# Decode attention over a window cache: pieces of four sequences at a time, in turn over four groups of output partitions

**Profile.** How to read it: one execution, slowest core, us unless ns; L and a number is a source line. 1 busy time by engine, 2 the same in 40 slices (tenths; PEclk the granted TensorE clock), 3 DMA queues, 4 the chain that set the end, 5 groups by cost and what they waited for, 6 DMA issues and landing times. The chain is left out here.

```text
span 3634.0 us, 54589 instructions
## 1 busy us (share of the span) xinstructions
PE 3381.6 (93%) x20435; PEld 2046.0 (56%) x20435; DVE 2581.0 (71%) x5334; ACT 1309.6 (36%) x2581; POOL 1028.2 (28%) x1074
## 2 busy tenths in 40 slices
PE   7999998869899988799999999997899999999997
PEld 4668664246546654465655555554455555555554
DVE  4222443145442369999999999996888888888887
ACT  3000343132120012367767677663222222222222
POOL 0000000000000000488999989993111111111110
PEclk9999889977799999999999999999999999999998
DMA  3220933542342235478887788879877887788874
GB/s 140 93 98 24 344 120 147 194 163 93 108 161 74 74 125 190 147 249 279 285 291 263 275 279 283 289 257 377 345 289 285 298 299 294 285 298 297 295 283 155
DMA packets 213104, 803.41 MB, mean 221 GB/s; under 512 B 33824, under 2 KB 92320, under 8 KB 169088
## 3 DMA queue, kind: packets, MB, share of 16 engines
q1 hardware_dynamic: 176000, 531.81, 40.5%
q0 software_dynamic: 36864, 268.45, 21.0%
HBM read 665.19 MB, written 201.98 MB: 239 GB/s over the span
## 5 line engine op out<-in xcount | busy, mean ns | idle before, releaser
L1670 PE MATMUL psum<-arena 128*128 128x400 f16 x6144 | 1095.8, 336 | 53.8 <-DVE arena L1718 53.4
L2027 PE MATMUL psum<-arena 128*128 128x400 f16 x6144 | 1049.6, 332 | 27.9 <-DVE arena L2073 27.9
L1670 PEld LDWEIGHTS psum<-arena 128*128 128x128 f16 x6144 | 597.0, 99 | 481.0 <-DVE arena L1718 62.6
L2027 PEld LDWEIGHTS psum<-arena 128*128 128x128 f16 x6144 | 596.5, 97 | 481.0 <-DVE arena L2073 28.3
L1642 POOL TENSOR_SCALAR arena<-arena 128x128 f16<-128x128 f16 x800 | 712.2, 904 | 54.1 <-DVEq L1848 26.3
L116 POOL DMA_INDIRECT arena<-in_experts,arena x256 | 304.1, 1188 | 1176.1 <-DVE arena L149 1079.3
L135 ACT ACTIVATE arena<-arena 128x1 f32<-128x1 f32 x256 | 51.6, 202 | 932.8 <-DVE arena L128 932.7
L149 DVE SCALAR_TENSOR_TENSOR arena<-arena 128x1024 f32<-128x1024 f32 x256 | 331.8, 1296 | 18.6 <-issue 2.8
L2080 DVE TENSOR_TENSOR arena<-arena,psum 128x800 f32<-128x800 f32 x256 | 252.0, 984 | 108.2 <-PE psum L2027 108.2
L128 DVE CUSTOM_DVE_ANT_0 arena<-arena 128x1024 f32<-128x1024 f32 x256 | 311.3, 1219 | 16.2 <-DMA arena<-in_experts,arena 15.3
L1899 ACT ACTIVATE arena<-arena 128x128 f16<-128x128 f16 x800 | 245.1, 388 | 88.9 <-DVE arena L1856 88.7
(11 more groups left out here) (230 smaller groups left out, 3741.1 us busy)
## 6 DMA issues: line engine op xcount, KB each, us to landing
arena<-in_u_feat SPq DMA_DIRECT2D x128, 512.0 KB, 6.7
arena<-in_experts SPq DMA_DIRECT2D x128, 512.0 KB, 5.3
scratch_acts<-arena SPq DMA_DIRECT2D x128, 400.0 KB, 4.1
arena<-scratch_gates SPq DMA_DIRECT2D x32, 1600.0 KB, 7.7
arena<-scratch_acts SPq DMA_DIRECT2D x128, 400.0 KB, 6.7
scratch_gates<-arena SPq DMA_DIRECT2D x48, 1024.0 KB, 6.8
out_k_win_sample<-in_cache_k SPq DMA_DIRECT2D x32, 1022.0 KB, 21.7
out_v_win_sample<-in_cache_v SPq DMA_DIRECT2D x32, 1022.0 KB, 21.2
```

Of the source, the lines that this page charges most:

```text
L1670: last = pe.matmul(psum[:, 2 * p + k, 0:SLD], w[:, s, q, :], xs[:, q, k * SLD:(k + 1) * SLD], start=q == 0 and w is u_hi and xs is x_hi, s ...
L2027: last = pe.matmul(psum[:, 2 * (n % BANKS) + i, 0:SLD], w[:, s, k, q * P:(q + 1) * P], hs[:, s, k, i * SLD:(i + 1) * SLD], start=k == 0 an ...
```

**Timings so far.**

| | us |
|---|---|
| three runs | 3616.18, 3620.8 (median), 3634.34 |
| span of the profiled execution | 3634.0 |
| start of `attend_sample` (its first load) | 595.16 |
| start of the next stage (its first load) | 735.81 |
| length of the stage between them | 140.65 |

**Computes.**

```python
def dilated_branch_sample(q, kk, vv, dil, steps, n_buf):
    # query i (buffer index n_buf+i) reads keys at n_buf+i-j*dil, j = 0..steps
    ...
    s = jnp.einsum('bthd,btjhd->bthj', q, kg, preferred_element_type=jnp.float32)
    s = jnp.where(valid[None, :, None, :], s, -jnp.inf)
    m = jnp.max(s, axis=-1)
    p = jnp.exp(s - m[..., None])
    l = jnp.sum(p, axis=-1)
    acc = jnp.einsum('bthj,btjhd->bthd', p, vg.astype(jnp.float32))
    return m, l, acc

def attention_sample(q, k, v, cache_k, cache_v):
    kk = jnp.concatenate([cache_k.astype(k.dtype), k], axis=1)
    vv = jnp.concatenate([cache_v.astype(v.dtype), v], axis=1)
    parts = [dilated_branch_sample(q, kk, vv, d, w // d, n_buf) for (w, d) in ATT_BRANCHES]
    out = combine_branches(parts).astype(q.dtype)
    ...
```

**Change tried.** The loads no longer bring one sequence each. A piece of keys is now one chunk of 128 features for the four sequences of a round (`keys_feat[n]`, n = 4 r + q, still 1792 KB); a piece of values is one block of 128 positions for four sequences (`vals_tok[n]`, n = 7 r + k, 1024 KB). There are four key buffers in place of two and six value buffers, which lie on the memory of the key buffers. PE takes a piece and multiplies the four sequences in turn, each into its own 32 output partitions. The products of the new tokens come at the end of a round. New semaphores say that a round's scores (`scored`) and values (`out_ready`) are done.

```diff
-        keys = [at(word, 4, NKEY), at(F0, 4, NKEY)]
-        vals = [at(word + 4 * NKEY, KT, 512), at(F0 + 4 * NKEY, KT, 512)]
+        CHUNK = ROUND * NKEY
+        homes = (word, F0)
+        keys = [at(homes[i // 2] + i % 2 * CHUNK, ROUND, NKEY) for i in range(4)]
+        vals = [at(homes[i // 3] + i % 3 * ROUND * 512, ROUND, 512) for i in range(6)]
...
-            def load_keys(b):
-                if b >= 2:
-                    sp.wait_ge(keys_used, b - 1)
-                sp.dma_start(keys[b % 2], x["keys_feat"][b]).then_inc(keys_loaded[b % 2], 16)
-
-            def load_vals(b):
-                if b >= 2:
-                    sp.wait_ge(vals_used, b - 1)
-                sp.dma_start(vals[b % 2], x["vals_tok"][b]).then_inc(vals_loaded[b % 2], 16)
+            def load_keys(n):
+
+                if n >= 4:
+                    sp.wait_ge(keys_used, n - 3)
+                sp.dma_start(keys[n % 4], x["keys_feat"][n]).then_inc(keys_loaded[n % 4], 16)
+
+            def load_vals(n):
+                if n < 6:
+                    sp.wait_ge(keys_used, 6 if n < 3 else 8)
+                else:
+                    sp.wait_ge(vals_used, n - 5)
+                sp.dma_start(vals[n % 6], x["vals_tok"][n]).then_inc(vals_loaded[n % 6], 16)
...
-            def scores(b):
-                rows = slice(32 * (b % ROUND), 32 * (b % ROUND) + 32)
-                bank = 2 * (b // ROUND)
-                pe.wait_ge(keys_loaded[b % 2], 16 * (b // 2 + 1))
-                for (k0, k1, where) in ((0, 512, bank), (512, NKEY, bank + 1)):
-                    for q in range(4):
-                        pe.matmul(psum[rows, where, 0:k1 - k0], q_apart[:, q, b, :], keys[b % 2][:, q, k0:k1],
-                                  start=q == 0, stop=q == 3)
+            def scores(r):
+
                 for q in range(4):
-                    last = pe.matmul(psum[rows, bank + 1, NKEY - 512:NCOL - 512], q_apart[:, q, b, :], k_new[:, q, :],
-                                     start=q == 0, stop=q == 3)
-                last.then_inc(keys_used, 1)
+                    pe.wait_ge(keys_loaded[q], 16 * (r + 1))
+                    for (k0, k1, bank) in ((0, 512, 2 * r), (512, NKEY, 2 * r + 1)):
+                        for b in range(ROUND):
+                            last = pe.matmul(psum[32 * b:32 * b + 32, bank, 0:k1 - k0],
+                                             q_apart[:, q, ROUND * r + b, :], keys[q][:, b, k0:k1],
+                                             start=q == 0, stop=q == 3)
+                    last.then_inc(keys_used, 1)
...
-            def values(b):
-                r, col = b // ROUND, 32 * (b % ROUND)
+            def values(r):
                 pe.wait_ge(turn_copied, 2 * r + 2)
-                pe.wait_ge(vals_loaded[b % 2], 16 * (b // 2 + 1))
-
-                out = psum[col:col + 32, 6 + r, :]
                 for k in range(KT):
-                    pe.matmul(out, turned[:, k, col:col + 32], vals[b % 2][:, k, :], start=k == 0, stop=False)
-                last = pe.matmul(out, turned[0:NS, KT, col:col + 32], m["v"][0:NS, TT, :], start=False, stop=True)
-                last.then_inc(vals_used, 1)
+                    n = KT * r + k
+                    pe.wait_ge(vals_loaded[n % 6], 16 * (n // 6 + 1))
+                    for b in range(ROUND):
+                        last = pe.matmul(psum[32 * b:32 * b + 32, 6 + r, :], turned[:, k, 32 * b:32 * b + 32],
+                                         vals[n % 6][:, b, :], start=k == 0, stop=False)
+                    last.then_inc(vals_used, 1)
+                for b in range(ROUND):
+                    last = pe.matmul(psum[32 * b:32 * b + 32, 6 + r, :], turned[0:NS, KT, 32 * b:32 * b + 32],
+                                     m["v"][0:NS, TT, :], start=False, stop=True)
+                last.then_inc(out_ready, 1)
```

More of the change, by code:

```diff
@@ L971, in attend_sample @@
         word += 8
-        keys = [at(word, 4, NKEY), at(F0, 4, NKEY)]
-        vals = [at(word + 4 * NKEY, KT, 512), at(F0 + 4 * NKEY, KT, 512)]
-        assert word + 4 * NKEY + KT * 512 <= WORDS
+        CHUNK = ROUND * NKEY
+        homes = (word, F0)
+        keys = [at(homes[i // 2] + i % 2 * CHUNK, ROUND, NKEY) for i in range(4)]
+        vals = [at(homes[i // 3] + i % 3 * ROUND * 512, ROUND, 512) for i in range(6)]
+        assert word + 2 * CHUNK <= WORDS and 3 * ROUND * 512 <= 2 * CHUNK
         f, k, silus = feat[:, FHF, :, :], mix[:, 4:8, :], (feat[:, FHQ, :, :], feat[:, FHG, :, :])
-        word = F0 + 4 * NKEY + KT * 512
+        word = F0 + 2 * CHUNK
         resets = at(word, T); word += T
@@ L986, in attend_sample @@
         constants_loaded = sem("sample_constants_loaded")
-        keys_loaded = [sem(f"keys_loaded{i}") for i in range(2)]
-        vals_loaded = [sem(f"vals_loaded{i}") for i in range(2)]
+        keys_loaded = [sem(f"keys_loaded{i}") for i in range(4)]
+        vals_loaded = [sem(f"vals_loaded{i}") for i in range(6)]
         zeroed = sem("q_zeroed")
@@ L992, in attend_sample @@
         vals_used = sem("vals_used")
+        scored = sem("sample_scored")
+        out_ready = sem("sample_out_ready")
         max_ready = sem("sample_max_ready")
@@ L1005, in _ @@
             sp.dma_start(bias, x["bias_sample"]).then_inc(constants_loaded, 16)
-            def load_keys(b):
-                if b >= 2:
-                    sp.wait_ge(keys_used, b - 1)
-                sp.dma_start(keys[b % 2], x["keys_feat"][b]).then_inc(keys_loaded[b % 2], 16)
-            def load_vals(b):
-                if b >= 2:
-                    sp.wait_ge(vals_used, b - 1)
-                sp.dma_start(vals[b % 2], x["vals_tok"][b]).then_inc(vals_loaded[b % 2], 16)
+            def load_keys(n):
[8 more added lines that the diff above has]
+                sp.dma_start(vals[n % 6], x["vals_tok"][n]).then_inc(vals_loaded[n % 6], 16)
             load_keys(0)
+            load_keys(1)
             sp.wait_ge(new_ready, 9)
+            load_keys(2)
             sp.dma_start(logits, x["lb_logits"]).then_inc(constants_loaded, 16)
             sp.dma_start(resets, x["resets"]).then_inc(constants_loaded, 16)
[L1021 to L1029, removed]
+            for n in range(3, 8):
+                load_keys(n)
+            for n in range(2 * KT):
+                load_vals(n)
         @block.gpsimd
@@ L1037, in _ @@
         def _(pe):
-            def scores(b):
-                rows = slice(32 * (b % ROUND), 32 * (b % ROUND) + 32)
-                bank = 2 * (b // ROUND)
-                pe.wait_ge(keys_loaded[b % 2], 16 * (b // 2 + 1))
-                for (k0, k1, where) in ((0, 512, bank), (512, NKEY, bank + 1)):
-                    for q in range(4):
-                        pe.matmul(psum[rows, where, 0:k1 - k0], q_apart[:, q, b, :], keys[b % 2][:, q, k0:k1],
-                                  start=q == 0, stop=q == 3)
-                for q in range(4):
-                    last = pe.matmul(psum[rows, bank + 1, NKEY - 512:NCOL - 512], q_apart[:, q, b, :], k_new[:, q, :],
-                                     start=q == 0, stop=q == 3)
-                last.then_inc(keys_used, 1)
+            def scores(r):
+                for q in range(4):
+                    pe.wait_ge(keys_loaded[q], 16 * (r + 1))
[5 more added lines that the diff above has]
+                    last.then_inc(keys_used, 1)
+                for q in range(4):
+                    for b in range(ROUND):
+                        last = pe.matmul(psum[32 * b:32 * b + 32, 2 * r + 1, NKEY - 512:NCOL - 512],
+                                         q_apart[:, q, ROUND * r + b, :], k_new[:, q, :], start=q == 0, stop=q == 3)
+                last.then_inc(scored, 1)
             def turn(r):
@@ L1078, in _ @@
             pe.wait_ge(new_ready, 9)
-            for b in range(SB):
-                scores(b)
+            for r in range(2):
+                scores(r)
             for r in range(2):
                 turn(r)
-                for b in range(ROUND * r, ROUND * r + ROUND):
-                    values(b)
+                values(r)
                 turn_out(r)
@@ L1139, in write_out @@
             def write_out(r):
-                dve.wait_ge(vals_used, ROUND * r + ROUND)
+                dve.wait_ge(out_ready, r + 1)
                 if r >= 1:
@@ L2221 @@
         **hgrn_constants(),
-        "keys_feat": ck[:, key_positions()].transpose(0, 2, 1).reshape(SB, 4, P, NKEY).transpose(0, 2, 1, 3),
-        "vals_tok": cv[:, key_positions()].reshape(SB, NKEY // P, P, 512).transpose(0, 2, 1, 3),
+        "keys_feat": ck[:, key_positions()].transpose(0, 2, 1).reshape(2, 4, 4, P, NKEY).transpose(0, 2, 3, 1, 4)
+                     .reshape(8, P, 4, NKEY),
+        "vals_tok": cv[:, key_positions()].reshape(2, 4, NKEY // P, P, 512).transpose(0, 2, 3, 1, 4)
+                    .reshape(2 * NKEY // P, P, 4, 512),
         "lb_logits": a["hgrn_lb_logits"].reshape(2, G, P).transpose(2, 0, 1),
```

4 lines of the change are left out of this document (2 added, 2 removed).

**After the run.** New time over old: 0.9836, so faster.

| | before | after |
|---|---|---|
| median, us | 3627.6 (four runs, 3616.2 to 3638.3) | 3574.6 (four runs, 3559.0 to 3576.6) |
| span of the profiled execution | 3634.0 | 3572.4 |
| length of `attend_sample` | 140.65 | 82.64 |

The ratio after to before is 0.9836, with a 95% interval of 0.9804 to 0.9869; of 3627.6 us that is 59.5 us, between 47.5 and 71.1. The two medians, of four runs each, lie 53.0 us apart. The forecast was 59 us saved and 3562 us (3552 to 3587). In the profiled executions the stage gave 58.0 of the 61.6 us between the spans; the other 3.6 lie in later stages, which the change does not touch: from the stage's end to the end of the span it is 2898.2 us before and 2894.5 after, and 2891 to 2900 over the kernels of this study. The stage itself begins between 578 and 599 us, though nothing ahead of it differs in most of them.

What follows compares the result with a forecast made beforehand. Loads were taken as the bound of attend_sample: the last value piece lands at 670.5, the stage ends at 677 in place of 735.8, 59 us saved. 3620.8 - 59 = 3562 us, range 3552 to 3587.

Steps and rivals of the forecast that it cites:

- The mechanism: In attend_sample, groups side by side on PE and a queue that never empties make loads the bound: 59 us saved, chance 0.84.
- Groups side by side: On PE, matmuls of different output groups overlap: with four at once, 1.5 us a key piece and 0.86 a value piece, high clock.
- The rival of one group at a time: In attend_sample, groups take turns and PE is the bound: stage ends at 722, saving 14 us, time 3607; chance 0.07.
- The rival of two at a time at the low clock: On PE, 6.0 us a key piece and 3.4 a value piece: stage ends about 718, time 3603; chance 0.05.
- The slower rival, an emptied PE: Each of 160 group changes empties PE: stage ends 45 us later than before, time 3666; chance 0.04.
- Loads: In attend_sample, keys load at 428 GB/s, values at 424, the queue never empty; half the value loads alone would cost 16 us.
- Landings: In attend_sample, PE starts on keys at 604.3, the last key piece lands at 635.8, the last value piece at 670.5.
- Decays, softmax, gates: DVE's and ACT's chain in attend_sample starts 8.6 us later because the constants land later, and this costs nothing.
- The two covers: Time in hand before PE needs results: 5.0 us for the first probabilities, 4.6 us for ACT's second copy of transposed probabilities.
- The first transposes: On PE, they start at the last scores' end, about 638; values start at 640.0, the second round's at 658.7.
- The end: From the last value piece to the next stage's first load: stage ends at 676.1 (clock high) or 678.5 (low), 677 taken.
- From the stage to the median: The stage's 59 us saving, taken from the runs' median of 3620.8, gives 3562.

Runs made afterwards that it cites:

- e8: Kernel after, but all sequences of all key and value pieces write one group (new tokens' products keep four): stage 120.51 us, ratio to before 0.9942.
- e3: Kernel after, but at most two loads of a kind under way, the four groups kept: stage 112.32 us, ratio to before 0.9936.
- e4: Kernel before, its pieces and PE order kept, with four buffers of each kind and all keys issued ahead of the values: stage 127.02 us, ratio to before 0.9951.
- e7: Kernel after, loading only two of the four sequences of each value piece: stage 71.00 us, ratio to before 0.9820.
- e2: Kernel after, with two output groups in each piece and the other two in the next: stage 83.97 us, ratio to before 0.9850.
- e5: Kernel after, with its first two key pieces loaded in the stage before and the bias moved behind them: stage 75.87 us, ratio to before 0.9822.
- after, again: Kernel after, unchanged, run a second time: stage 82.91 us, median 3574.0 us, ratio to before 0.9830.
- e1: Kernel after, but the four sequences of a piece write one group, which changes from piece to piece: stage 92.53 us, ratio to before 0.9861.

**Why the prediction was right, step by step.**

- **The mechanism.** Right, and shown from both sides: take the groups away and the stage is 120.5 (e8), take the depth away and it is 112.3 (e3). Alone, the depth gives 13.6 (e4) or 20.1 (e8), the groups give 28.3 (e3), and both together 58.0. So 10 to 16 us come only from the two at once; but my theory that neither alone makes a gain was too strong, since the groups alone make half of it.
- **Groups side by side.** Argued from one overlap of two groups; the four records in 0.64 us confirm it, and more than was needed. The rival of one group at a time put the stage's end at 722; e8, which is that case, ends 120.5 us after its start, 715.8 on the same scale. Its price was some 6 us too high, mostly for the new tokens' value products, which e8 leaves side by side; the mechanism does not happen. The rival of two at a time at the low clock is out by the last two narrow windows: four at once at 0.85. The slower rival, an emptied PE, is out by the same rows. What four groups need at the low clock was an estimate: records stand 0.85 us apart there (granted clock 0.50), twice the 0.43, which makes 3.0 us for a key piece (hence 607.3 for the first piece's use) and 1.7 for a value piece. 3.21 and 1.94 came, still under the loads' 4.3 and 2.5.
- **Loads.** The rate held: 431 GB/s among keys and 421 among values while PE reads, for 428 and 424 taken; the trace of before has 424 too (630 to 635), beside the 426, 427 and 433 of the earlier trace rows. The queue never ran empty (the loads' share is 1.00 over 600 to 671), and e3 shows that to be a condition: shallow, it costs 30 us, where the bound in the range was 16. That bound was sized on half of the value loads alone and left out keys and the rounds' pauses.
- **Landings.** The first key piece is used from 604.42, as forecast (604.3), the last value piece from 671.81, where 670.5 was the forecast landing. One step between key pieces, 622.86 to 628.46, is 5.6 us and not 4.3, and this 1.3 is carried to the end. The loads' rate does not drop by as much (431 and 419 GB/s in the two windows), and e7 has such a step at the same piece (606.85 to 612.30). The likely cause is the packet of the instruction queue at 622.61, above: fifteen of the sixteen completion marks of that piece came as forecast. Of the last value piece twelve are in by 670.46 and the last at 671.76.
- **Decays, softmax, gates.** Every due time held within 0.1 us: constants 614.25 (614.3), logarithm 625.60, exponential 630.63, prefix sums 632.68 to 641.78. The two covers came out larger than said: 7.8 us in place of 5.0 and 8.8 in place of 4.6, since PE came later: the last key piece landed 1.2 us late and was then multiplied at the low clock (3.21 us).
- **The first transposes** were to start at about 638 and started at 640.53, for the same two reasons; the second round's values at 663.06 in place of 658.7. This term was mis-sized: I had the clock high between the rounds, and it was 0.50 from 655 to 660. It did no harm, because PE caught up with the loads, as the prediction had it, but by little, and that margin is luck: its wait for the last piece was 1.15 us, and a round longer by more than that would have put the low clock on the path. No run shows what sets the clock: behind a wait of 0.97 us a key piece ran at 0.50 (608.61, 3.21 us), behind one of 2.39 us at 1.00 (628.46, 1.71 us). With the loads as the bound the mean of 0.71 cost nothing up to the last piece (at 0.92, in e2, the stage was no shorter); behind it e5 shows 1.3 us.
- **The end.** From the last piece to the next stage 6.1 us, forecast 5.6 to 8.0. The stage's end at 677.93 was forecast as 677: landing 1.3 late, tail shorter by 0.4 than the middle value taken.
- **From the stage to the median.** The saving was 58.0 in the trace and 59.5 by the ratio, 59 in the forecast; yet the median came out at 3574.6, 12.6 above the 3562 named. 6.8 of it lie in the base: 3620.8 was a median of three runs, and the fourth run of the kernel before brought it to 3627.6. The rest is scatter: the medians of four runs each lie 53.0 apart. Beside "after, again" seventeen runs of the kernel before give 3631.9; less 59 that is 3573, and that kernel's median was 3574.0. The range held both; its lower bound of 3553 is two below its own terms (3620.8 - 59.7 - 6 = 3555), and nothing hangs on it.

**What to carry to other kernels.**

Where matmuls have 32 output partitions, as here, order the loops so that neighbours write different groups; that takes pieces that hold data for several groups at once, so it is a matter of how loads are cut, too. Here that alone gave half of the gain (28.3 us). With PE up to four times quicker (four records in 0.42 us, where one took 0.43) this stage was bound by its loads, and the other half (29.7) came only with a queue deep enough to go on through PE's pauses; the deep queue by itself gave 14 to 20. Then what started the first loads earlier counted almost in full (8.1 of 8.6 us up to the last piece), and with the deep queue PE's clock counted only behind the last load.

**Not expected of the hardware.**

- Four groups of float32 records run at the full rate of each, at either clock: 0.42 us for four at a granted clock of 1.00, where one alone took 0.43, and 0.85 at 0.50, where one alone took 0.85.
- PE runs ahead over a change of group. In e1, with a change each 8 records, a record took 0.25 us on average in place of 0.43: the last four records of a piece run in pairs with the first four of the next.
- A lower clock can come with a shorter time: PE's mean clock in the stage fell from 0.94 to 0.71 while the stage became 58 us shorter, and at 0.92 (e2) it was no shorter.
